# The FFN's gate and up columns computed with tokens on partitions, and the gated columns turned by TensorE

### What is the reference?

```python
def rms_norm(x, gain):
    x32 = x.astype(jnp.float32)
    y = x32 * lax.rsqrt(jnp.mean(x32 * x32, axis=-1, keepdims=True) + EPS) * gain.astype(jnp.float32)
    return y.astype(x.dtype)

...
        x = x + mixed @ w_o[layer]

        h2 = rms_norm(x, norm2_gain[layer])
        gate, up = split_cols(h2 @ w_ffn_in[layer], (FF_HIDDEN, FF_HIDDEN))
        x = x + (jax.nn.silu(gate) * up) @ w_ffn_out[layer]
...
```

### Which lines change?

- An FFN input slab now holds half the rows of 256 gate and 256 up columns. Two slabs make a pair; 128 tokens are the stationary operand and the weights move, 512 wide, into one bank for each half of the tokens. There are 11 pairs.
- The norm's root is then a number per partition: it is the scale of Silu, which ScalarE reads from the bank, and the scalar of one VectorE operation, which multiplies the up columns with it and with Silu's result. The spread of the root and its row are gone.
- The gated columns have tokens on partitions. TensorE turns them by four transposes per pair, in the middle of the second slab of the next pair; ScalarE takes the high part from that bank and VectorE the low part, both 512 wide. The last pair is turned within the output product.
- Semaphores of the split mixer outputs are merged into one, and the counts of the root's spread are kept apart, since only one norm still uses it.

```diff
@@ -1195,13 +1196,11 @@
         act_H = sb("act_H", [P, FT, T], F32R, ctx=ff)
         act_L = sb("act_L", [P, FT, T], F32R, ctx=ff)
         gate = sb("gate", [P, BANKS, T], ctx=ff)
-        both = sb("both", [P, BANKS, T], ctx=ff)
-        silu_ready, both_ready = sem("silu_ready"), sem("ffn_both_ready")
+        hidden = sb("hidden", [P, BANKS, T], ctx=ff)
+        silu_ready, hidden_turned, hidden_ready = sem("silu_ready"), sem("ffn_hidden_turned"), sem("ffn_hidden_ready")
         s_in, s_out = FIRST_SLAB["ffn_in"], FIRST_SLAB["ffn_out"]
         mem_in = sb("mem_in", [P, NT, D], ctx=ff)
         mem_diag = sb("mem_diag", [P, NT, P], ctx=ff)
-        root_diag = sb("root_diag", [P, NT, P], ctx=ff)
-        root_row = sb("root_row", [P, T], ctx=ff)
         parts = sb("square_sums", [P, NT, 4], ctx=ff)
         mid_norm = RawNorm(src_in, 1, NT, range(4, 8))
         x_squares2 = sb("squares2", [P, D], ctx=ff)
@@ -1210,9 +1209,12 @@
         first_chunk = [psum[:, b, 0:256] for b in (s_wo % BANKS, 7)]
         end_slabs(4)
         ff_banks = state["banks"]
-        gated = lambda i: i + 1 + 3 * max(i - 1, 0)
-        tiles = lambda n: 3 * n + min(n + 1, FT)
-        up_of = lambda s: psum[:, 5 if s == s_in else s % BANKS, T:2 * T]
+        N_PAIRS = N_FFN_IN // 2
+        gate_of = lambda p, t: gate[:, 2 * (p % 2) + t, :]
+        hidden_of = lambda p, t: hidden[:, 2 * (p % 2) + t, :]
+        in_bank = lambda p, t: pair_bank(s_in + 2 * p, t)
+        turn_bank = lambda p: psum[:, 2 if p == N_PAIRS - 1 else 6 + p % 2, :]
+        own_root = lambda t: rstd[:, NT + t:NT + t + 1]
         end_slabs(FT)
         ff.close()
 
@@ -1310,7 +1312,7 @@
         s_w2 = FIRST_SLAB["win2"]
         mix_norm, att_norm = OwnNorm(2), OwnNorm(3)
         W2_BANK = (0, 1, 2, 0, 1, 0, 1)
-        last_norm = RawNorm(src_in, 2, 0, (2, 3, 1, 5))
+        last_norm = RawNorm(src_in, 2, 0, (2, 3, 1, 5), spreads=True)
         copied_slabs = lambda sl: state["banks"] + sl + 1
         SC_BANK, PTC_BANK = (7, 4), (2, 7)
         c_scores = lambda g: psum[:, 2 + g, 448:448 + NCMP]
@@ -1323,7 +1325,7 @@
             @block.tensor
             def _(pe):
                 project(pe, s_hg + N_EARLY_OUT, 4 - N_EARLY_OUT, turned_slab, src_b, read=out_banks)
-                pe.wait_ge(os_split, 1)
+                pe.wait_ge(out_split, 3)
                 project(pe, s_sb, 4, turned_slab, src_in, before=4 - N_EARLY_OUT, read=out_banks)
 
             @block.scalar
@@ -1345,7 +1347,7 @@
                 for i in range(N_EARLY_OUT, 4):
                     split_lo(dve, s_hg + i + 1)
                     if i == N_EARLY_OUT:
-                        split_os.lo(dve).then_inc(os_split, 1)
+                        split_os.lo(dve).then_inc(out_split, 1)
                         dve.wait_ge(sig_ready, 2)
                         for e in range(N_EARLY_OUT):
                             dve.tensor_tensor(flat(mix, e), proj[:, SIG_HG + e, :], proj[:, SIG_GA + e, :], ALU.mult)
@@ -1438,38 +1440,47 @@
                                        k == 0, k == KD - 1)
                     mm.then_inc(slab_used, 1)
 
-                def part_of_tile(s, c, ks):
-                    w = weights_of(s % RING, KD)
-                    for k in ks:
-                        if s == s_in:
+                def tile_of_slab(s, t):
+                    w = weights_of(s % RING, KD // 2)
+                    for i in range(KD // 2):
+                        k = KD // 2 * (s % 2) + i
+                        if s < s_in + 2:
                             mid_norm.wait_lo(pe, k)
-                        mm = three(pe, up_of(s) if c else psum[:, s % BANKS, 0:T], [v[:, k, c * P:(c + 1) * P] for v in w],
-                                   [v[:, k, :] for v in src_in], k == 0, k == KD - 1)
+                        mm = three(pe, psum[:, pair_bank(s, t), :], [v[:, k, t * P:(t + 1) * P] for v in src_in],
+                                   [v[:, i, :] for v in w], k == 0, k == KD - 1)
                     return mm
 
+                def turn_hidden(p):
+                    pe.wait_ge(bank_read, ff_banks + NT * (p + 1))
+                    if p >= 2:
+                        pe.wait_ge(hidden_ready, p - 1)
+                    for j in range(2):
+                        for t in range(NT):
+                            mm = pe.transpose(turn_bank(p)[:, j * T + t * P:j * T + (t + 1) * P],
+                                              hidden_of(p, t)[:, j * P:(j + 1) * P], ident[:, :])
+                    mm.then_inc(hidden_turned, 1)
+
                 for s in range(s_in, s_in + N_FFN_IN):
+                    p = (s - s_in) // 2
                     pe.wait_ge(split_ready, s + 1)
-                    pe.wait_ge(bank_read, ff_banks + s - s_in - BANKS + 1)
-                    if s == s_in:
-                        part_of_tile(s, 0, range(6))
-                        pe.wait_ge(x_added, 4)
-                        mid_norm.turn(pe, 3)
-                        part_of_tile(s, 1, range(6))
-                        part_of_tile(s, 0, (6, 7))
-                        mm = part_of_tile(s, 1, (6, 7))
-                    else:
-                        part_of_tile(s, 0, range(KD))
-                        if s == s_in + 1:
-                            pe.wait_ge(pool_chain.sem, state["ones_ready"])
-                            mid_norm.spread(pe, all_ones[:, :], root_diag, 4)
-                        mm = part_of_tile(s, 1, range(KD))
+                    for t in range(NT):
+                        if s % 2 == 0:
+                            pe.wait_ge(bank_read, ff_banks + s - s_in - BANKS + t + 1)
+                        mm = tile_of_slab(s, t)
+                        if t == 0 and s == s_in:
+                            pe.wait_ge(x_added, 4)
+                            mid_norm.turn(pe, 3)
+                        elif t == 0 and s % 2 == 1 and p > 0:
+                            turn_hidden(p - 1)
                     mm.then_inc(slab_used, 1)
 
                 for i in range(N_FFN_OUT):
                     s = s_out + i
                     pe.wait_ge(split_ready, s + 1)
-                    pe.wait_ge(both_ready, tiles(min(2 * i + 2, FT)))
+                    pe.wait_ge(hidden_ready, i + 1)
                     w = weights_of(s % RING, 2)
+                    if i == 2:
+                        turn_hidden(N_PAIRS - 1)
                     if i == 5:
                         pe.wait_ge(pool_chain.sem, state["mem_diag_ready"])
                         for t in range(NT):
@@ -1477,6 +1488,8 @@
                                            start=True, stop=True)
                         mm.then_inc(M_["turned"], 1)
                     for n in range(NT):
+                        if i == 0 and n == 1:
+                            pe.wait_ge(hidden_ready, N_PAIRS - 1)
                         for kk in range(2):
                             for c in range(2):
                                 mm = three(pe, psum[:, 4 + 2 * n + c, :],
@@ -1514,22 +1527,36 @@
                 split_hi(act, s_in + 1)
                 mid_norm.hi(act, 3)
                 add_squares(3)
-                def silu(i):
-                    act.wait_ge(both_ready, gated(i))
-                    g = gate[:, (s_in + i) % BANKS, :]
-                    act.activation(g, g, ACT.Silu).then_inc(silu_ready, 1)
-
-                for s in range(s_in + 1, s_in + N_FFN_IN):
-                    split_hi(act, s + 1)
-                    silu(s - s_in - 1)
-                silu(FT - 1)
+
+                def silu(p):
+                    act.wait_ge(slab_used, s_in + 2 * p + 2)
+                    if p == 0:
+                        act.wait_ge(rstd_ready, mid_norm.root)
+                    for t in range(NT):
+                        act.activation(gate_of(p, t), psum[:, in_bank(p, t), 0:T], ACT.Silu, scale=own_root(t))\
+                           .then_inc(silu_ready, 1)
+
+                def hidden_hi(p):
+                    act.wait_ge(hidden_turned, p + 1)
+                    act.activation(flat(act_H, p), turn_bank(p), ACT.Copy).then_inc(silu_ready, 1)
+
+                split_hi(act, s_in + 2)
+                for p in range(1, N_PAIRS):
+                    split_hi(act, s_in + 2 * p + 1)
+                    silu(p - 1)
+                    split_hi(act, s_in + 2 * p + 2)
+                    hidden_hi(p - 1)
                 for i in range(N_FFN_OUT):
                     split_hi(act, s_out + i + 1)
+                    if i == 0:
+                        silu(N_PAIRS - 1)
+                    elif i == 2:
+                        hidden_hi(N_PAIRS - 1)
                     if i in (2, 3):
                         t = i - 2
                         if t == 0:
                             act.wait_ge(M_["landed"], 16 * (NT + 1))
-                            act.wait_ge(both_ready, tiles(FT))
+                            act.wait_ge(bank_read, ff_banks + FT)
                         else:
```

(69 more changed lines are left out.)

### Where does the old version spend its time?

The page is one execution under the profiler, slowest core; times in us unless marked ns, Lnnn a source line. Parts: engine busy times, 40 slices in busy tenths (PEclk is TensorE's granted clock), DMA queues, the critical chain, the costliest instruction groups (busy, mean ns, idle before and its releaser), DMA issues. The chain is left out here.

```text
span 784.0 us, 12392 instructions; the slowest of 8 cores (772.6 to 784.0 us)
## 1 busy us (share of the span) xinstructions
PE 719.0 (92%) x5324; PEld 606.6 (77%) x5324; DVE 466.3 (59%) x687; ACT 332.1 (42%) x389; POOL 84.0 (11%) x123
## 2 busy tenths in 40 slices
PE   7999999999899999999999999999899899249876
PEld 7998878799888889999999998888789675113222
DVE  3575787695556656667667676365637112766444
ACT  4455666333599974454333343425245111010000
POOL 1400006001000000000000000103220001414310
PEclk9999999999999999999999999999899988555555
DMA  8554555413413334556877664548649995499995
GB/s 253 186 205 165 211 171 199 171 54 108 162 57 117 128 134 162 176 178 235 289 243 269 222 258 165 205 171 255 247 153 323 336 342 204 153 321 336 341 339 232
DMA packets 24918, 166.14 MB, mean 212 GB/s; under 512 B 3229, under 2 KB 3781, under 8 KB 5664
## 3 DMA queue, kind: packets, MB, share of 16 engines
q1 hardware_dynamic: 19248, 129.09, 47.6%
q0 software_dynamic: 5600, 36.25, 13.9%
q10 hardware_dynamic: 16, 0.01, 0.0%
HBM read 165.20 MB, written 0.14 MB: 211 GB/s over the span
## 5 line engine op out<-in xcount | busy, mean ns | idle before, releaser
L145 DVE TENSOR_TENSOR wL<-ring,wH 128x2048 fp32r<-128x2048 f32 x86 | 197.1, 2292 | 127.1 <-ACT wH L137 125.2
L137 ACT ACTIVATE wH<-ring 128x2048 fp32r<-128x2048 f32 x85 | 162.7, 1914 | 175.4 <-PE psum L151 129.8
L149 PE MATMUL psum<-inH,wH 128*128 128x256 f32 x712 | 205.0, 288 | 4.4 <-DVE wL L145 3.4
L150 PE MATMUL psum<-inL,wH 128*128 128x256 f32 x712 | 202.5, 284 | 0.0
L151 PE MATMUL psum<-inH,wL 128*128 128x256 f32 x712 | 202.4, 284 | 0.0
L149 PEld LDWEIGHTS psum<-inH,wH 128*128 128x128 f32 x712 | 137.6, 193 | 6.8 <-DVE wL L145 4.8
L150 PEld LDWEIGHTS psum<-inL,wH 128*128 128x128 f32 x712 | 137.7, 193 | 0.0
L151 PEld LDWEIGHTS psum<-inH,wL 128*128 128x128 f32 x712 | 137.5, 193 | 0.0
L149 PE MATMUL psum<-wH,inH 128*128 128x512 f32 (+1 forms) x240 | 83.7, 349 | 0.7 <-DVE wL L145 0.6
L150 PE MATMUL psum<-wL,inH 128*128 128x512 f32 (+1 forms) x240 | 82.1, 342 | 0.0
L151 PE MATMUL psum<-wH,inL 128*128 128x512 f32 (+1 forms) x240 | 82.0, 342 | 0.0
(11 more groups left out here) (495 smaller groups left out, 1066.9 us busy)
## 6 DMA issues: line engine op xcount, KB each, us to landing
ring<-in_w_stream SPq DMA_DIRECT2D x86, 1024.0 KB, 5.5
own_ring<-in_w_own SPq DMA_DIRECT2D x15, 1024.0 KB, 14.8
ring<-in_w_own SPq DMA_DIRECT2D x4, 1024.0 KB, 20.6
own_late_h<-in_w_own SPq DMA_DIRECT2D x4, 1024.0 KB, 17.8
own_late_l<-in_w_own SPq DMA_DIRECT2D x3, 1024.0 KB, 12.9
w<-in_cmp_w POOLq DMA_DIRECT2D x2, 1024.0 KB, 12.9
x<-in_w_own SPq DMA_DIRECT2D x2, 1024.0 KB, 9.6
ring<-in_w_stream SPq DMA_DIRECT2D x2, 512.0 KB, 10.8
```

Source lines behind the costliest of these rows:

```text
L137: act.activation(wH[:, slot, :], ring[:, slot, :], ACT.Copy).then_inc(hi_ready, 1)
L145: dve.tensor_tensor(wL[:, slot, :], ring[:, slot, :], wH[:, slot, :].bitcast(F32), ALU.subtract).then_inc(split_ready, 1)
L149: pe.matmul(out_, lhs[0], rhs[0], start=start, stop=False)
L150: pe.matmul(out_, lhs[0], rhs[1], start=False, stop=False)
```

### How fast was the old version?

| what | value |
|---|---|
| median of 3 runs | 797.28 us |
| lowest and highest run | 784.78 and 804.39 us |
| profiled execution, its own time | 785.76 us |
| span of its slowest core (core 1) | 784.0 us |
| spans of the 8 cores | 772.6 to 784.0 us |
| TensorE busy | 719.0 us, 92% |
| VectorE busy | 466.3 us, 59% |
| ScalarE busy | 332.1 us, 42% |
| HBM read | 165.20 MB |

### What did the forecast say?

TensorE was taken to bound the gate and up stretch, loads close behind; its terms summed to between 1.7 us saved and 1.8 lost. With about 1 us gained and the time put between the earlier lowest and median: 791 us, range 781 to 801.

### Faster or slower?

The edit cost 1.7% of the run time.

| | before | changed |
|---|---|---|
| first comparison: median of 7 runs each | 797.30 us | 801.45 us |
| lowest and highest | 784.78 and 849.51 us | 796.12 and 857.51 us |
| ratio, 95% interval | | 1.0174 (1.014 to 1.0209) |
| the same two kernels again, later, on chip 5: median | 781.96 us (17 runs) | 781.49 us (12 runs) |
| ratio there, 95% interval | | 0.9995 (0.998 to 1.001) |

A forecast was written before the change was run, and what follows sets the result against it.

The forecast's parts named there:

- the upper price of a wide product: Gate and up columns: a product 512 wide was put at 0.227 to 0.233 us, 119.7 to 123.2 us in all.
- The sum: TensorE work in the gate and up columns: products gain 3.5 to 7.0 us, 40 more transposes take 5.3 us.
- What reaches the end of the kernel: Whole kernel: expected about 1 us faster, with chance 0.91 of a time within 2%.
- stall from eviction in bursts: Gate and up columns: bursts of bank reads make slabs late, 11 x 1.11 us, some 809 us; over 2% slower: 0.04.
- the loads stand close behind: Gate and up slabs: ScalarE waited 35.8 us for landings, so a faster TensorE would give part of its gain back.
- the time itself: Whole kernel: 791 us, between the lowest and the median time of before, range 781 to 801.

### Why the prediction missed

**What the change does at equal clocks: right in kind, a little low in size.** The forecast compared 1056 products 256 wide at 0.12 us with 528 products 512 wide at 0.227 to 0.233 us, added 40 transposes at 0.13 us at most, and got between 1.7 us saved and 1.8 us lost. Measured were 0.12 and 0.2276 us, a gain of 126.7 - 120.2 = 6.5 us. A block of four transposes holds TensorE for 0.44 us. Ten of the eleven blocks in the stretch cost 4.4 us, the last one lengthens the output stretch by 0.4 to 0.5 us, and the spread of the root that goes was a block of the same 0.44 us. That makes 2.1 us saved, and the FFN's end moved from 539.5 to 537.6 us (means of eight cores on one chip), 1.9 us earlier. Only the size was off: the transposes were priced by a bound of 0.13 us each and took 0.11, and the upper price of a wide product, 0.233 us, was that of the output product, not of this one. The sum leaves out waits for slabs, 0.7 to 1.9 us on the cores of the changed kernel and 0 to 2.4 on those of the kernel before. Two runs confirm the terms. With the change kept but the products left 256 wide, the gate and up stretch (from the norm's last turn to the first product of the output) was 129.0 us instead of 123.8, and the kernel took 786.16 us instead of 781.49. With each pair turned twice the stretch was 3.2 us longer, and the kernel 4.4 us in runs without a core at a mean clock of 0.90 or below.

**What reaches the end of the kernel: next to nothing, as forecast.** In runs without a core at a mean clock of 0.90 or below, both times on chip 5, the kernel was 0.25 us faster in one comparison (781.74 to 781.49 us) and 2.5 in another (783.06 to 780.61), its mean core span shorter by 1.1 and 2.6 us. The last part of the kernel, after the FFN, takes 232 to 238 us on the six cores of one execution that kept their clock in it, and the kernel's time is the largest of eight such spans, so 2 us in front of it are hard to see in a median.

**No stall from eviction in bursts.** The way to the slower side that the forecast named, TensorE waiting once per pair for late slabs (12 us), did not happen. At full clock TensorE waited for split slabs between 0.7 and 1.9 us in all over the stretch, in one to three waits, on the eight cores of one execution. That the loads stand close behind held: on one of these cores, with 1.0 us of such waits, ScalarE waited for landings for 30.5 us, and of 4.4 us of added transposes about 1 fitted into waits.

**The step that failed: the time itself, put between the lowest and the median time of before at 791 us, with a range of 781 to 801.** That read the spread of the three times, 784.8 to 804.4 us, as noise of one kind. It was two kinds: executions of 779 to 787 us, and executions of 788 us and more, in which at least one pair of neighbouring cores was granted 0.81 of full speed for so long that its mean clock was 0.90 or less. All 131 runs whose core clocks are known, of both kernels and two variants, fall into one or the other so. The measured median of 801.45 us, just above the range, comes from the second kind: in all 7 runs of the changed kernel the slowest core was one whose mean clock was 0.883 or less, while the cores at 0.914 and more had a mean span of 776.1 us. The same code had medians of 781.49 and 781.84 us in two later comparisons, with such cores in none of 12 runs and in 5 of 12. The ratio of 1.0174 overstates what happened even in the first comparison, where the medians are 0.5% apart (797.30 and 801.45 us): it keeps runs of 797 to 802 us of the changed kernel, all with a low pair, and sets them against about 786 us of the kernel before, while 5 of that kernel's 7 runs took 797 us or more. In the profiled execution cores 4 and 5 had 0.81 from 292 to 452 us, turned the norm at 355.8 instead of 351.6 us and took 135.0 instead of 124.1 us for the gate and up stretch; together that is the 15 us by which their FFN ended later.

The Trainium skill, "TensorE: Matmul & The Clock Gate", Part 1 (the HAM clock gate), describes a peak-current limiter that takes the whole die to 13/16 of 2.4 GHz once a third core of it runs dense matmuls. This case's level agrees, 0.81. Its reach does not: all eight cores ran dense products, and in the profile of the changed kernel's 796.12 us only cores 4 and 5 fell while 6 and 7 of the same die kept 0.915 and 0.921 in the mean; the measurement decides.

**Does the change bring the low clock?** Nothing shows that it does, and it isn't excluded. All three profiled executions of the changed kernel have a low pair, and so has one of three of the kernel before (cores 0 and 1 from 626 us). Ahead of the FFN it began in two executions of the changed kernel, at 292 us in one, and from the start and at 298 us on two pairs of the other; behind the FFN it began between 562 and 629 us, in both kernels. On chip 5, with the two kernels side by side, it gave a mean clock of 0.90 or less to some core in 18 of 36 runs of the kernel before and in 5 of 12 of the changed one; in an earlier comparison there in 1 of 17 and 0 of 12; on chip 0 in 9 of 30 runs of the kernel before. In the first comparison it struck all 7 runs of the changed kernel; of the kernel before only the times of these runs are known, and 5 of its 7 were 797 us or more, where every run elsewhere had a low core. Five of 7 against 7 of 7 is too little to tell. So it is with the longest times, over 810 us: 3 of 12 runs of the changed kernel and 2 of 11 with each pair turned twice against none of 36 of the kernel before, run beside them, but 5 of 47 of the kernel before in the two other later comparisons, and one of 7 of each in the first.

**Is the changed kernel hurt more by it?** A product 512 wide takes 15% longer at 0.81 (0.2276 to 0.2626 us), one 256 wide 11% (0.120 to 0.133). Under a low clock over the whole stretch the new form would add 528 x 0.035 = 18.5 us and the old one 1056 x 0.013 = 13.7, an estimate from these rows. Whole executions do not settle it: cores with a mean clock of 0.878 to 0.89 had a mean span of 789.9 us in the changed kernel (4 cores) and 788.3 in the kernel before (14 cores) on chip 5, but 795.5 us in the changed kernel's first comparison (14 cores) and 795.6 in the kernel before on chip 0 (2 cores), so times at one mean clock differ by more than the estimate between comparisons. No profile caught the kernel before with the low clock in its FFN, so this stays open.

### What carries over to other kernels?

Before a small change is judged on many cores, sort the runs by the mean granted clock of their cores: here that splits 779 to 787 us from 788 and more, while the change is worth 2 us. Look also at which runs a ratio keeps of either kernel. Where the times of the kernel before spread by more than the forecast's sum, find out from the clocks whether they are one group or two, and give each its own time and chance. Products of twice the width need half the weight loads and took less (0.2276 us for one of 512 against 0.240 for two of 256), but where the result must then be turned, eleven blocks of four transposes at 0.44 us, 4.8 us, give back about three quarters of the 6.5 us.

### What did the runs show of the hardware?

- A granted clock of 0.81 came to neighbouring cores (0 and 1, 2 and 3, 4 and 5, 6 and 7) within about a microsecond of each other, each counted from its own start: from 292 to 452 us in one execution (cores 4 and 5) and in another from the start to 341 us on cores 0 and 1, with 0.81 on cores 6 and 7 from 298 to 457 us; the other pair of the same die had no 0.81 in that time. Its beginnings recur at like places of the program in different executions: 292 and 298 us, 562 and 564 us, and 616, 618, 626 and 629 us. Why is not shown.
- At 0.81 neither width slowed by the full 1 / 0.81 = 1.23: a 512-wide product by 1.15, a 256-wide one by 1.11. As an estimate from the same rows, with 2.4 GHz as full clock: 512 columns in 0.2626 us at 0.81 of it are 1.00 column per cycle, and 256 in 0.133 us 0.99; at full clock 512 in 0.2276 us are 0.94, and 256 in 0.120 us 0.89. What takes the rest at full clock is not shown.
- With the low clock in the last 170 us of the kernel, where the experts' rows are gathered, it cost little: 784.31 us with cores 4 and 5 at 0.81 from 616 us to about 668.
